# Low parts of the feed-forward operands by negative copy and accumulating DMA

## The diff under test

The low part of the token sums, of "b" and of "d" is no longer subtracted on VectorE. ScalarE writes minus the high part into the low buffer, and a DMA issued by GpSimd adds the operand to it. The other low parts stay on VectorE. The token operands are laid out by contraction step, so that a step is one contiguous row. VectorE's steps for making the token sums stand closer together, and the next pair's weight sums wait until the "d" DMA has read the old ones.

```diff
-        steps.extend(q["b"] + ([] if first["fresh"] else q["d"]))
+        steps.extend(q["b"] + q["d"])
...
-            if p == run[0] and first["fresh"]:
-                steps.append(("s_hi", (p, "d")))
-            steps.extend([("s_lo", (p, "b")), ("s_lo", (p, "d"))])
...
-    spread = [("b_sum", 0), ("b_norm", 1), ("b_lo", 0), ("b_sum", 1), ("b_norm", 2), ("b_lo", 1), ("b_sum", 2), ("b_norm", 3), ("b_lo", 2),
-              ("b_sum", 3), ("b_lo", 3)]
+    spread = [("b_sum", 0), ("b_norm", 1), ("b_sum", 1), None, ("b_norm", 2), ("b_sum", 2), None, ("b_norm", 3), ("b_sum", 3)]
...
+        def low_added(e, p, role):
+
+            e.wait_ge(b_low if role == "b" else d_low, 16 * (p + 1))
...
# SyncE, before a unit is loaded into a raw buffer
+                                if units[n - RAW]["w"] == "w_up" and "pair" in units[n - RAW]:
+                                    low_added(sp, units[n - RAW]["pair"], "b")
...
# TensorE
-                                    pe.wait_ge(S.b_lo_s, k + 1)
+                                    pe.wait_ge(b_added[k % 2], 16 * (2 * l + k // 2 + 1))
...
-                        pe.wait_ge(split_lo, q["nb"] + 1)
+                        low_added(pe, p, "b")
...
-                        pe.wait_ge(sums_lo, 2 * p + 2)
+                        low_added(pe, p, "d")
...
# ScalarE
+                            if role == "b":
+                                af(lo, raw[:, n % RAW], ACT.Copy, scale=-1.0).then_inc(b_neg, 1)
...
-                            af(hi, w_sum[:, 2], ACT.Copy).then_inc(sums_hi, 1)
+                            af(hi, w_sum[:, 2], ACT.Copy)
+                            af(lo, w_sum[:, 2], ACT.Copy, scale=-1.0).then_inc(d_neg, 1)
...
-                            af(b_hi[:, :, j, :], b_new[j % 2][:, 0:7, :], ACT.Copy).then_inc(S.b_hi_s, 1)
+                            af(b_hi[:, j], b_new[j % 2][:, 0:7, :], ACT.Copy)
+                            af(b_lo[:, j], b_new[j % 2][:, 0:7, :], ACT.Copy, scale=-1.0).then_inc(S.b_neg, 1)
...
# VectorE, before the weight sums of pair p
-                            dve.wait_ge(sums_lo, 2 * p)
+                            dve.wait_ge(sums_lo, p)
+                            low_added(dve, p - 1, "d")
...
-                            v.tensor_tensor(b_lo[:, :, j, :], b_new[j % 2][:, 0:7, :], b_hi[:, :, j, :].bitcast(F32), ALU.subtract).then_inc(S.b_lo_s, 1)
...
# GpSimd
+                    def add_weights(p, role):
+
+                        pool.wait_ge(b_neg if role == "b" else d_neg, p + 1)
+                        if p:
+                            low_added(pool, p - 1, role)
+                        q, lo = pairs[p], pair_weights(p, role)[1]
+                        src = raw[:, q["nb"] % RAW] if role == "b" else w_sum[:, 2]
+                        nc.gpsimd.dma_start(lo.bitcast(F32), src, accum_op=ALU.add).then_inc(b_low if role == "b" else d_low, 16)
+
+                    for k in range(KH):
+                        pool.wait_ge(S.b_in, k + 1)
+                        pool.wait_ge(S.b_neg, k + 1)
+                        nc.gpsimd.dma_start(b_lo[:, k].bitcast(F32), b_new[k % 2][:, 0:7, :], accum_op=ALU.add).then_inc(b_added[k % 2], 16)
+                    for kind, j in PLAN.steps[l]:
+                        if kind == "s_hi" and j[1] in "bd":
+                            add_weights(*j)
```

More of the change, by code:

```diff
@@ L317, in build_layer @@
                     steps.append((("hi", "lo")[part], ahead_of))
-                if spread:
-                    what, k = spread.pop(0)
-                    steps.extend([(what, k), ("b_hi", k)] if what == "b_sum" else [(what, k)])
+                step = spread.pop(0) if spread else None
+                if step:
+                    steps.extend([step] + ([("b_hi", step[1]), ("b_lo", step[1])] if step[0] == "b_sum" else []))
         pair_run([m for m in ms if m >= PLAIN_FF])
@@ L358, in __init__ @@
         self.layer_units = [1 + max(u for m, _, _, u in self.tiles if m == l) for l in range(DEPTH)]
+        self.lows = [n + 1 - sum(u["w"] == "w_up" and "pair" in u for u in self.units[:n + 1]) for n in range(len(self.units))]
         self.tile_of = {(l, k, j): (n, u) for n, (l, k, j, u) in enumerate(self.tiles)}
@@ L527, in hybrid_streaming_encoder_step @@
         b_words = 7 * KH * HALF
-        b_hi = region("b_hi", [P, 7, KH, HALF], F32R, at=-front)
-        b_lo = region("b_lo", [P, 7, KH, HALF], F32R, at=b_words - front)
+        b_hi = region("b_hi", [P, KH, 7, HALF], F32R, at=-front)
+        b_lo = region("b_lo", [P, KH, 7, HALF], F32R, at=b_words - front)
         top[0] = 2 * b_words - front
@@ L567, in hybrid_streaming_encoder_step @@
         p_x = [sem(f"p_x{c}") for c in range(KT // 2)]
+        b_added = [sem(f"b_added{r}") for r in range(2)]
+        b_neg, d_neg = sem("b_neg"), sem("d_neg")
+        b_low, d_low = sem("b_low"), sem("d_low")
         products, forks, joins = sem("products"), sem("forks"), sem("joins")
@@ L593, in __init__ @@
                 self.hid_in, self.g_act_s, self.hid_hi_s, self.hid_lo_s = s("hid_in"), s("g_act_s"), s("hid_hi_s"), s("hid_lo_s")
-                self.b_in, self.b_hi_s, self.b_lo_s = s("b_in"), s("b_hi_s"), s("b_lo_s")
+                self.b_in, self.b_neg = s("b_in"), s("b_neg")
                 self.b_normed = s("b_normed")
@@ L712, in weights @@
                             if n >= RAW:
-                                sp.wait_ge(split_lo, n - RAW + 1)
+                                if units[n - RAW]["w"] == "w_up" and "pair" in units[n - RAW]:
+                                    low_added(sp, units[n - RAW]["pair"], "b")
+                                else:
+                                    sp.wait_ge(split_lo, PLAN.lows[n - RAW])
                                 if units[n - RAW]["w"] == "w_gate" and "pair" in units[n - RAW]:
@@ L869, in product @@
                                 if r == 0 and q["fresh"] and x == B11:
-                                    pe.wait_ge(S.b_lo_s, k + 1)
-                                mm(o, wl, b_hi[:, x, k, :], start=start and k == 0, stop=False, skip_group_check=not start)
-                                mm(o, wh, b_lo[:, x, k, :], start=False, stop=False, skip_group_check=not start)
-                                last = mm(o, wh, b_hi[:, x, k, :], start=False, stop=k == KH - 1, skip_group_check=not start)
+                                    pe.wait_ge(b_added[k % 2], 16 * (2 * l + k // 2 + 1))
+                                mm(o, wl, b_hi[:, k, x, :], start=start and k == 0, stop=False, skip_group_check=not start)
+                                mm(o, wh, b_lo[:, k, x, :], start=False, stop=False, skip_group_check=not start)
+                                last = mm(o, wh, b_hi[:, k, x, :], start=False, stop=k == KH - 1, skip_group_check=not start)
                             return last
-                        pe.wait_ge(split_lo, q["na"] + 1)
+                        pe.wait_ge(split_lo, PLAN.lows[q["na"]])
                         if r == 0:
@@ L883, in pair @@
                         product(b, wa, 0, B11, True).then_inc(products, 1)
-                        pe.wait_ge(sums_lo, 2 * p + 1)
+                        pe.wait_ge(sums_lo, p + 1)
                         if r:
@@ L907, in project @@
                         if k_from == 0:
-                            pe.wait_ge(split_lo, n + 1)
+                            pe.wait_ge(split_lo, PLAN.lows[n])
                             if u["first"] and t >= 2:
@@ L1218, in split_pair @@
                         q, i = pairs[p], pairs[p]["at"]
-                        hi = pair_weights(p, role)[0]
+                        hi, lo = pair_weights(p, role)
                         if role in "ab":
@@ L1577, in split_pair @@
                         hi, lo = pair_weights(p, role)
[L1578 to L1581, removed]
-                        else:
-                            dve.wait_ge(sums_hi, 2 * p + (1 if role == "c" else 2))
-                            src, done = w_sum[:, 0:2].rearrange("p s k c -> p (s k) c") if role == "c" else w_sum[:, 2], sums_lo
+                        if role == "a":
+                            dve.wait_ge(split_hi, q["na"] + 1)
+                            src, done = raw[:, q["na"] % RAW], split_lo
+                        else:
+                            dve.wait_ge(sums_hi, p + 1)
+                            src, done = w_sum[:, 0:2].rearrange("p s k c -> p (s k) c"), sums_lo
                         v.tensor_tensor(lo, src, hi.bitcast(F32), ALU.subtract).then_inc(done, 1)
@@ L1590, in normed_halves @@
                         if k >= 2:
-                            dve.wait_ge(S.b_lo_s, k - 1)
+                            dve.wait_ge(b_added[k % 2], 16 * (2 * l + k // 2))
                         r = rstd[:].rearrange("p (h t) -> p h t", h=2)
```

## The computation

```python
xn = rmsnorm(x, g_ffn)
x = x + (jax.nn.silu(xn @ w_gate) * (xn @ w_up)) @ w_down     # w_gate, w_up: 1024 x 2816
```

## Baseline

| | before |
|---|---|
| median of 3 runs (lowest, highest) | 1778.88 us (1778.12, 1780.71) |
| profiled execution, time / span | 1779.38 / 1777.6 us |
| busy: TensorE, VectorE, ScalarE, GpSimd | 97%, 63%, 40%, 1% |
| chain that ended last: TensorE, VectorE, ScalarE | 82%, 10%, 3% |
| DMA, mean over the span | 93 to 95 GB/s, engines busy 30% |
| TensorE's waits at the pair line for a low part of weights | 7.8 us in 2 waits, one in each layer |

### One profiled run, no edit

One profiled execution on the slowest core, in us unless ns is written; L12 is line 12 of the kernel. 1 busy time (PEld: TensorE's weight loads), 2 busy tenths in 40 slices (PEclk: granted clock), 3 DMA queues, 4 the chain that ended last, 5 costly groups with the idle time before them and its releaser, 6 DMA issues.

```text
span 1777.6 us, 33634 instructions
## 1 busy us (share of the span) xinstructions
PE 1723.5 (97%) x13928; PEld 1649.1 (93%) x13928; DVE 1117.7 (63%) x2340; ACT 705.1 (40%) x1234; POOL 21.6 (1%) x22
## 2 busy tenths in 40 slices
PE   7999999999998999999999999999999989999996
PEld 7899889998898999999999988899889989999996
DVE  5675776544478658558566666745444884784764
ACT  4311445433344325335432134544333552452442
POOL 0100000000000000000001000000000000000000
PEclk9999999999999999999999999999999999999998
DMA  5322134223222323323332222242231223332332
GB/s 197 94 68 79 67 91 139 85 81 115 82 80 79 99 88 105 98 85 107 106 136 72 61 88 72 92 143 84 90 118 60 84 87 92 95 103 88 96 107 74
DMA packets 52638, 168.37 MB, mean 95 GB/s; under 512 B 6920, under 2 KB 9992, under 8 KB 51976
## 3 DMA queue, kind: packets, MB, share of 16 engines
q1 hardware_dynamic: 52488, 166.23, 30.0%
HBM read 155.02 MB, written 11.15 MB: 93 GB/s over the span
## 4 chain that ended last, share of the span: by engine, by line
PE 82%; DVE 10%; ACT 3%; issue 3%; DMA 0%; SPq 0%; DVEq 0%; ACTq 0%
PE proj L933 16%; PE proj L935 15%; PE proj L936 15%; PE proj L871 7%; PE proj L873 7%; PE proj L872 7%; PE work L1129 2%; PE work L1145 2%; DVE w_lo L1451 2%; PE work L1116 1%; PE proj L923 1%; PE work L976 1%; PE proj L924 1%; PE proj L925 1%; DVE s_a L1866 1%
## 5 line engine op out<-in xcount | busy, mean ns | idle before, releaser
L935 PE MATMUL proj<-xn_lo,w_hi 128*128 128x272 f32 x1376 | 372.9, 289 | 0.0
L936 PE MATMUL proj<-xn_hi,w_hi 128*128 128x272 f32 x1376 | 372.1, 289 | 0.0
L933 PE MATMUL proj<-xn_hi,w_lo 128*128 128x272 f32 x1376 | 295.8, 297 | 15.6 <-DVE w_lo L1427 9.5
L935 PEld LDWEIGHTS proj<-xn_lo,w_hi 128*128 128x128 f32 x1376 | 261.3, 190 | 0.0
L936 PEld LDWEIGHTS proj<-xn_hi,w_hi 128*128 128x128 f32 x1376 | 260.7, 189 | 0.0
L1451 DVE TENSOR_TENSOR w_lo<-raw,w_hi 128x1024 fp32r<-128x1024 f32 (+1 forms) x197 | 236.6, 1203 | 37.2 <-ACT w_hi L1189 36.0
L1189 ACT ACTIVATE w_hi<-raw 128x1024 fp32r<-128x1024 f32 (+1 forms) x197 | 202.0, 1033 | 134.2 <-PE proj L936 133.3
L933 PEld LDWEIGHTS proj<-xn_hi,w_lo 128*128 128x128 f32 x1376 | 216.7, 190 | 21.6 <-DVE w_lo L1427 9.5
L1538 DVE TENSOR_TENSOR xT<-xT,proj 128x272 f32<-128x272 f32 x160 | 62.8, 434 | 226.8 <-PE proj L936 226.8
L935 PE MATMUL proj<-hid_lo,w_hi 128*128 128x272 f32 x704 | 189.5, 288 | 0.0
L936 PE MATMUL proj<-hid_hi,w_hi 128*128 128x272 f32 x704 | 189.2, 288 | 0.0
(11 more groups left out here) (328 smaller groups left out, 3439.8 us busy)
## 6 DMA issues: line engine op xcount, KB each, us to landing
raw<-in_weights SPq DMA_DIRECT2D x270, 512.0 KB, 3.6
out_k_fm<-kh SPq DMA_DIRECT2D x8, 272.0 KB, 2.1
out_y_fm<-y SPq DMA_DIRECT2D x8, 272.0 KB, 2.4
m_in<-in_mem SPq DMA_DIRECT2D x2, 1024.0 KB, 7.9
bias<-in_bias SPq DMA_DIRECT2D x2, 1024.0 KB, 6.8
out_p_att_v<-vtok_a SPq DMA_DIRECT2D x8, 256.0 KB, 2.0
out_mk_fm<-mkT SPq DMA_DIRECT2D x8, 256.0 KB, 3.8
xkT<-in_mem_kT SPq DMA_DIRECT2D x8, 256.0 KB, 3.2
```

What stands on the lines that cost most here:

```text
L933: mm(pb[h][:, 0:HALF], wl, xh[:, a:b], start=first, stop=False)
L935: mm(pb[h][:, 0:HALF], wh, xl[:, a:b], start=False, stop=False)
L936: last = mm(pb[h][:, 0:HALF], wh, xh[:, a:b], start=False, stop=final)
```

## Measured

The edit cost 2.1% of the run time.

| | before | after |
|---|---|---|
| median (lowest, highest), 4 runs each | 1778.5 us (1778.01, 1780.71) | 1815.0 us (1814.59, 1815.66) |
| ratio to before, 95% interval | | 1.0207 [1.0195, 1.0219] |
| span of the profiled execution | 1777.6 us | 1812.9 us |

The change made the kernel slower by 36.5 us. VectorE's busy time fell as meant (1117.7 to 1044.3 us), ScalarE's rose (705.1 to 771.0 us), and neither is busy for more than 58% of the span.

What follows compares the result with a forecast made beforehand. TensorE was taken to bound the paired feed-forward stretch, the other engines having slack except at run heads. Minus 12, plus 20, plus 14, less some overlap, gave about 16 us slower: 1795 us, range 1774 to 1832.

Steps and rivals of the forecast that it cites:

- 34 us lost at the heads: First pairs of the six runs: chain of rounded copy, negative copy and accumulating DMA stalls TensorE; 20 us plus 14 us.
- 20 at the four later ones: At four later heads TensorE stalls some 3.5 us on the seventh product's bank, with slow clock perhaps 5: 20 us.
- 14 at the two first: At the two first heads the copies stand behind hidden-tile work and lose about 7 us each, 14 in all.
- less some overlap: Deduction from the sum of minus 12, plus 20, plus 14, giving about 16 us slower; no size of its own stated.
- The mechanism at the head: Next pair's sums wait for the last sum's DMA; in-order VectorE's addition at 661.49 moves to about 666, stalling TensorE.
- so both go: about 6 us a layer, 12 us in all: Before each layer's first pair, TensorE's 3.90 us wait and some 2 us of slow matmuls after it both disappear.
- That rolling pairs would hide their DMAs: Once a run of pairs is rolling, each DMA has over 7 us and should be hidden.
- The price of the DMA: Accumulating DMA of 512 KB: 4 to 5 us, estimated from a plain load's 3.6 us plus a second read.

## Review

### Why the prediction was right in its path and wrong in its size

The prediction forecast 1795 us, 16 us slower, from three terms: 12 us saved before the first pair of each layer, 34 us lost at the heads, the first pairs of the six runs of pairs (20 at the four later ones, 14 at the two first), and "less some overlap", 6 us taken off. Measured were 1815.0 us, 36.5 us slower.

**The main cause is the heads of the six runs of pairs, and it was foreseen.** There the chain of rounded copy, negative copy and accumulating DMA can't begin before the preceding tile ends, and nothing hides it. With the weights' low parts of the first pair of each run put back on VectorE, and everything else left as changed, the kernel took 1780.0 us: 35.0 us sit at the six heads, where 34 had been forecast, and everything else adds 1.5. That the two totals are so near is in part luck: the four later heads lost 24.0 us by the traces (20 forecast), which leaves the two first about 11 (14 forecast).

**The mechanism at the head was the one described.** The next pair's sums wait for the DMA that reads the last sum ("d"), and VectorE, working in order, then comes late with the addition that frees the seventh product's bank. In the second run the copy started at 663.00 and that addition at 675.52, 12.5 us later; the prediction had it at about 666 for a start at 653.97, 12 us later. (That pair had begun at 653.71, so 0.3 us before the copy and not 0.4; nothing hangs on it.) The stall on that addition was 16.1 us in six waits, 2.7 each (3.5 forecast), with matmuls at 0.43 us behind it; 6.0 us of waits for drains (ScalarE's copies of products out of their banks), which come behind its new negative copies, were not in the forecast. With only this wait removed, by a second buffer, the kernel took 1792.0 us: 23.0 of the 35.0 us. TensorE still waited 6.8 us there for drains. Most of the other 12.0 us belong to the third block ("b"): with the last sum back on VectorE in those pairs the kernel took 1789.2 us, and with the third block back too 1780.0, so its negative copy and DMA cost about 9.

**The step that failed is the saving: "so both go: about 6 us a layer, 12 us in all".** The 3.9 us wait did go in both layers, but for this term the prediction looked only at the engine that was relieved. The work went to ScalarE, whose 1.78 us negative copy was put in front of a hidden tile's high part; VectorE waited for that (2.69 us in layer 0, 1.01 before), the next weights' low part came late, and TensorE's waits for such a part in plain products grew from 5.6 to 14.2 us. So the first pair began no earlier: 46.1 us into the same stretch of layer 0, where it had been 45.7. With the token operands alone by DMA the kernel took 1776.9 us against 1778.3 (ratio 0.9993, 0.9984 to 1.0003): of 12 us nothing measurable was left. With the negative copy then moved behind the hidden tile's high part it took 1774.2 against 1777.3; the waits in plain products, 14.6 us with the tokens alone, fell to 9.2, and 4.6 us came back as TensorE waiting for the tokens' DMA, which lands 7.8 us after its issue.

**The second fault was "less some overlap".** The prediction gave no reason for it. The heads are 96 us and more apart, each stalls TensorE by itself, and by the traces the losses of the six runs, 35.8 us, add up to the whole difference between the spans (35.3). Without that deduction and without the saving the same terms give 34 us.

**That rolling pairs would hide their DMAs was right.** They take 10.5 to 10.6 us after as before, and the kernel with 30 of 36 pairs and all tokens by DMA was 1.0012 (1.0003 to 1.0021) of before.

**The price of the DMA was near.** 4 to 5 us were estimated for 512 KB; 4.9 and 5.3 us were measured (median to landing, by destination), and 4.4 us for the 256 KB of the last sum.

What stays open: how the third block's 9 us divide between its DMA and ScalarE's copy was not separated, and neither was what VectorE's closer steps for the token sums do to the plain tiles by themselves.

### What to carry to other kernels

Moving work off an engine that has slack saves only where that engine ends a wait; look next at what the new engine will put off, since its queue is in order too. A DMA in a dependent chain costs its latency, some 4 to 5 us here, wherever nothing runs ahead: in a rolling loop it hid, at each of six run heads it stalled TensorE. Where a source buffer is reused, count who waits for the DMA's read: the buffer's next writer stood in an in-order queue in front of the work that TensorE needed, and a second buffer gave back 23.0 us.

### What the runs showed of the hardware

The accumulating DMAs from buffer to buffer, kernel after (KB of one, median us to landing):

```profile
w_lo<-raw POOLq DMA_DIRECT2D x18, 512.0 KB, 4.9
far_lo<-w_sum POOLq DMA_DIRECT2D x36, 256.0 KB, 4.4
far_lo<-raw POOLq DMA_DIRECT2D x18, 512.0 KB, 5.3
b_lo<-b_new POOLq DMA_DIRECT2D x8, 952.0 KB, 7.8
```

A line through 256 KB (4.4 us) and 952 KB (7.8 us) has a fixed part of 3.1 us and 210 GB/s, so by it halving a small one gains little. It is an estimate: it gives 5.7 us for 512 KB, where 4.9 and 5.3 were measured. By the packets' shares they cost more per byte than the other queue, of loads and stores: 10.8% of the engines' time for 36.12 MB against 29.6% for 166.23 MB, 1.68 times as much. The Trainium skill's page "DMA: Bandwidth & Descriptors", section "Anatomy of one DMA — SWDGE (gpsimd) path", fits a DMA issued from GpSimd, with no figure for an accumulating one, by about 2.0 us and 436 GB/s, which would give 2.6, 3.2 and 4.2 us as an estimate for the three sizes. This case's accumulating ones took 4.4, 4.9 to 5.3 and 7.8 us, and the measurement decides.

GpSimd is held 0.86 us by issuing one, and two in a row are issued 1.04 us apart, so the second of two that are urgent starts a microsecond late.
